# First layer's combination, second layer's norm and the projection's head in one stage

## The chip, the core and the metric

One core of a Trainium2 chip runs the whole program in one launch; everything is float32. The metric is device time in microseconds, the median of three runs of the kernel. Times with a decimal point that are called "at 785.92" and the like are microseconds from the start of the profiled execution's span.

## What is computed

A two-layer trunk over 256 latent tokens `x` and 256 context tokens `ctx`, model width 1024. The change lies around the end of layer 0 and the start of layer 1. Of the reference, that is:

```python
# layer 0, end: two chosen expert rows per token, weighted by their gates
x   = x   + g2x * y_moe[x tokens]
ctx = ctx + g2c * y_moe[ctx tokens]
# layer 1, start
hx = modulate(rmsnorm(x,   norm_g[1, 0]), sh1x, sc1x)    # h * (1 + scale) + shift
hc = modulate(rmsnorm(ctx, norm_g[1, 0]), sh1c, sc1c)
q, k, v, gate, lf, lb = split(h @ w_in)                   # 512+512+1024+1024+16+16 columns
z = lr @ w_gate[d] + b_gate[d]                            # low-rank decay gates, d = 0, 1
mx = silu(c) @ w_mod[1] + b_mod[1]                        # sh1, sc1, g1, sh2, sc2, g2
```

`rmsnorm` divides a token's row by the root of its mean square and multiplies by a row of weights. Each expert row of a token has been written to DRAM (`expert_rows`) by the expert stages, and a table of slots tells where the two of each token lie.

## The kernel before

The 512 tokens are four tiles of 128 tokens (tiles 0 and 1 are `x`, tiles 2 and 3 `ctx`); the residual `X` stays in the on-chip memory with tokens on the partitions. The program is a list of stages (`hybrid_trunk`, the `steps` list). Each stage is one block with a hand-written instruction list for each engine, ordered by semaphores; the next stage's block begins when the one before is done on all engines. So nothing of a later stage starts early, except for transfers that an earlier stage issues for it.

Three stages matter, and one far ahead of them:

- `attention_stage` (layer 0, lines 630 to 847). Its 32 jobs are pipelined over TensorE, VectorE and ScalarE. Beside them it computes the shift and scale of layer 1's first norm: the bias row and four quarters of `w_mod` come over SyncE's queue (`load_bias`, `load_quarter`, lines 203 to 210), `multiply_quarter` multiplies them on TensorE into bank 7 after jobs 4, 9, 14 and 20, and at job 21 ScalarE copies the bank to `part` (line 795) and stores it to DRAM as rows (`store_rows_of_group`, lines 228 to 233). SyncE's queue carries, in this order: the mask, four loads of modulation rows, the bias, four windows of the position bias, the first quarter, two chunks of the output weights, then the other quarters.
- `combine_stage` for layer 0 (lines 1873 to 1915). For each tile: GpSimd gathers the two expert rows of every token (line 1889, two indirect DMAs of 512 KB), ScalarE scales the first by its gate (1904), VectorE adds the second (1913), multiplies by the modulation row `g2` (1914) and adds to `X` (1915). There are two pairs of buffers, so the gathers of tile 2 wait until tile 0 is added. When all rows have landed, SyncE loads the shift and scale rows back from DRAM, broadcast to all partitions (`load_modulation`, 1031 and 1032).
- `norm_stage(T, 1, 0, ...)` (lines 237 to 329, with `split=True`). SyncE loads the norm's weights as a broadcast row (258) and the first two chunks of `gla_w_in` (190). ScalarE squares the four tiles with a sum (272), one square root for all (274), VectorE folds the weights into the scale rows (289), then for each tile multiplies and adds rows of 1024 (313, 315); TensorE transposes the tile (327); ScalarE rounds it to the first part of the split form, `hT[:, 0]` (278), and VectorE takes the rest, `hT[:, 1]` (301).
- `gla_project_stage` (lines 1932 to 2166). A product of two split operands takes three matmuls. SyncE loads the 48 low-rank columns of `gla_w_in` (1988), ScalarE and VectorE split them (2095, 2113), TensorE multiplies them with all of `hT` (24 matmuls, 2010), and then come six chunks `c` of 512 columns, each in eight pieces `k` of 128 rows: ScalarE takes the first part of the weight piece (2059), VectorE the second (2153), TensorE multiplies (2038). Between the pieces stand the decay gates (2023, then VectorE 2142 and 2144) and VectorE's products for the other modulation rows (2128, two after each of the last four pieces of chunk 0) whose weights GpSimd's queue loads (1982). TensorE starts chunk 1 when the four gates of the first direction are through VectorE.

The first layer's own norm (`attn_project_stage`) is already written in another way: rows are only multiplied by the inverse root, transposed, and then shift and scale are applied as one number for each partition (`cols`, 580 to 590), and the parts of `hT` are taken piece by piece beside those of the weights (604 to 610).

## Time and profile before

| | |
|---|---|
| median of three runs | 1431.15 us (1429.54 to 1433.08) |
| the profiled execution | 1425.37 us, its span 1423.5 us |
| mean granted TensorE clock in it | 0.884 |
| busy share of the span: TensorE, VectorE, ScalarE, GpSimd | 79%, 47%, 34%, 7% |
| read from DRAM, written | 328.13 MB, 20.77 MB |

The profiled execution ran 5.8 us below the median of the runs. The shares are averages over stages with different limits, so they say little about one stage. Between 770 and 840 us of the span TensorE does next to nothing: layer 0's last expert matmul ends at 770.06, and the first matmul of layer 1's first chunk starts at 844.50.

### The profile page before, as it was taken

What the parts mean: (1) busy time and instruction counts of PE and PEld (TensorE: products, weight loads), DVE (VectorE), ACT (ScalarE), POOL (GpSimd) and SP (SyncE); (2) the same over time, 40 slices, a digit from 0 to 9 for tenths busy, and PEclk for the clock granted to TensorE, in tenths of its full rate; (3) what the DMA queues carried; (4) which work ended last, traced back from release to release, by engine and by line L of the source; (5) the groups of instructions that cost most, each with busy time, mean ns of one, the idle gap of its engine ahead of it and who ended that gap; (6) DMA issues with size and microseconds to landing.
All of it is one profiled execution on the core that took longest, in us unless ns stands there. A gap on an engine that the chain in (4) does not pass through costs nothing. (4 is left out here: it accounts for less than half of the span.)

```text
span 1423.5 us, 13612 instructions
## 1 busy us (share of the span) xinstructions
PE 1128.8 (79%) x5157; PEld 729.7 (51%) x5157; DVE 671.2 (47%) x1032; ACT 488.8 (34%) x701; POOL 95.6 (7%) x86
## 2 busy tenths in 40 slices
PE   4999987996965799999995068998954499777780
PEld 2677654565434678888884045775522233223230
DVE  1533225445135599888883577754532222111113
ACT  3422223343012567777772234533121010000001
POOL 0000003010001101000000111100000000000001
PEclk9999987897985899999998569999977699999995
DMA  9664327330019689999971756553035699999983
GB/s 371 247 227 178 118 104 289 133 119 3 0 42 381 237 341 395 407 414 415 413 313 54 257 178 235 207 208 118 1 122 212 276 348 390 400 402 399 401 360 111
DMA packets 67953, 349.80 MB, mean 246 GB/s; under 512 B 11304, under 2 KB 15528, under 8 KB 51116
## 3 DMA queue, kind: packets, MB, share of 16 engines
q1 hardware_dynamic: 51182, 299.92, 53.9%
q0 software_dynamic: 10000, 35.93, 7.1%
q10 hardware_dynamic: 6706, 13.07, 2.4%
q8 instruction: 42, 0.69, 0.2%
q14 instruction: 23, 0.19, 0.0%
HBM read 328.13 MB, written 20.77 MB: 245 GB/s over the span
## 5 line engine op out<-in xcount | busy, mean ns | idle before, releaser
L1576 PE MATMUL ps<-upper_split,low_split 128*128 128x512 f32 x768 | 189.2, 400 | 9.4 <-DVE low_split L1712 6.9
L1576 PEld LDWEIGHTS ps<-upper_split,low_split 128*128 128x128 f32 x768 | 146.3, 193 | 41.4 <-DVE low_split L1712 8.2
L488 PE MATMUL ps<-upper_split 128*128 128x512 f32 x576 | 138.6, 399 | 6.3 <-DVE upper_split L594 3.3
L488 PEld LDWEIGHTS ps<-upper_split 128*128 128x128 f32 x576 | 108.7, 191 | 37.7 <-issue 10.8
L1702 DVE TENSOR_TENSOR upper_split<-upper,upper_split 128x2048 fp32r<-128x2048 f32 x48 | 107.6, 2285 | 8.8 <-ACT upper_split L1645 8.8
L2038 PE MATMUL ps<-upper_split 128*128 128x512 f32 x432 | 106.9, 404 | 4.0 <-DVE low L2144 2.4
L1150 PE MATMUL ps<-ring,low 128*64 128x512 f32 x288 | 96.9, 647 | 15.9 <-DMA ring<-moe_w 14.3
L1702 DVE TENSOR_TENSOR ring_split<-ring,upper_split 128x2048 fp32r<-128x2048 f32 x46 | 103.2, 2286 | 8.8 <-ACT upper_split L1645 8.8
L1150 PE MATMUL ps<-upper,low 128*64 128x512 f32 x256 | 87.5, 636 | 20.5 <-DMA ring<-moe_w 12.4
L1645 ACT ACTIVATE upper_split<-upper 128x2048 fp32r<-128x2048 f32 x48 | 89.3, 1908 | 30.8 <-PE ps L1576 25.2
L1645 ACT ACTIVATE upper_split<-ring 128x2048 fp32r<-128x2048 f32 x46 | 85.6, 1908 | 33.0 <-PE ps L1576 33.0
L2038 PEld LDWEIGHTS ps<-upper_split 128*128 128x128 f32 x432 | 81.4, 190 | 30.2 <-issue 8.5
L1358 POOL DMA_INDIRECT low<-h_rows,keep x33 | 43.7, 1326 | 743.7 <-DVE keep L1509 330.9
L327 PE MATMUL ps<-keep,low 128*128 128x128 f32 x80 | 18.2, 403 | 78.1 <-DVE low L315 78.1
L594 DVE TENSOR_TENSOR upper_split<-ring,upper_split 128x512 fp32r<-128x512 f32 x48 | 32.9, 691 | 89.7 <-ACT upper_split L540 89.5
L1202 ACT ACTIVATE low<-ps 128x256 f32<-128x256 f32 x17 | 6.5, 383 | 176.1 <-PE ps L1159 176.1
L1150 PEld LDWEIGHTS ps<-upper,low 128*64 128x64 f32 x256 | 25.4, 146 | 67.1 <-issue 65.9
L2128 DVE SCALAR_TENSOR_TENSOR keep<-ring,keep 128x512 f32<-128x512 f32 x64 | 47.9, 748 | 21.6 <-PE ps L2050 15.8
L327 PEld LDWEIGHTS ps<-keep,low 128*128 128x128 f32 x80 | 14.7, 212 | 82.7 <-DVE low L315 82.7
L936 PE MATMUL ps<-ring,low 128*128 128x512 f32 x128 | 55.1, 592 | 0.0
L540 ACT ACTIVATE upper_split<-ring 128x512 fp32r<-128x512 f32 x48 | 30.0, 630 | 72.8 <-PE ps L488 72.8
L1222 DVE TENSOR_TENSOR low<-ps,low 128x256 f32<-128x256 f32 x17 | 7.2, 424 | 99.6 <-ACT low L1202 99.6
(293 smaller groups left out, 1659.8 us busy)
## 6 DMA issues: line engine op xcount, KB each, us to landing
upper<-moe_w SPq DMA_DIRECT2D x52, 2048.0 KB, 19.2
ring<-moe_w SPq DMA_DIRECT2D x42, 2048.0 KB, 11.3
ring<-w_mod SPq DMA_DIRECT2D x14, 2048.0 KB, 7.8
ring<-w_mod POOLq DMA_DIRECT2D x16, 1024.0 KB, 5.9
ring<-gla_w_in SPq DMA_DIRECT2D x6, 2048.0 KB, 11.1
ring<-att_w_in SPq DMA_DIRECT2D x5, 2048.0 KB, 8.0
low<-moe_w SPq DMA_DIRECT2D x5, 2048.0 KB, 41.4
expert_rows<-low ACTq DMA_DIRECT2D x16, 512.0 KB, 9.9
```

What stands on the lines that cost most here:

```text
L327: ins = pe.transpose(ps[:, 2 * (n % 2) + k // 4, (k % 4) * P:(k % 4 + 1) * P], h_row[:, n % 2, k * P:(k + 1) * P], ident)
L488: ins = pe.matmul(ps[:, g, :], left, right, start=(k == 0 and m == 0), stop=(k == KD - 1 and m == 2))
L540: act.activation(w[:, 0, k, :], raw(c)[:, k, :], ACT.Copy).then_inc(w_high, 1)
L594: dve.tensor_tensor(w[:, 1, k, :], raw(c)[:, k, :], w[:, 0, k, :].bitcast(F32), ALU.subtract).then_inc(w_low, 1)
L936: ins = pe.matmul(ps[:, 4 + m % 4, :], oT[:, k, n * P:(n + 1) * P], w[:, k, :], start=(k == 0), stop=(k == KD - 1))
L1150: ins = pe.matmul(ps[cols, b % 2, :], B.xT[:, b % 2, k, :], w[:, k, :], start=(k == 0), stop=(k == KD - 1))
L1358: pool.indirect_dma_start(T.f(LO, 2, D)[0:blk, e % 2, :], None, T.h2_dram, bass.IndirectOffsetOnAxis(ap=idx, axis=0)).then_inc(S.rows_land ...
L1576: ins = pe.matmul(ps[:, bank, :], tokens[:, part, k * P:(k + 1) * P], high[:, piece * HALF:(piece + 1) * HALF], start=(part == 0 and first ...
L1645: act.activation(high_slot(T, m)[:, at], raw_slot(T, m)[:, at], ACT.Copy).then_inc(S.w_high, 1)
L1702: dve.tensor_tensor(low_slot(T, m)[:, at], raw_slot(T, m)[:, at], high_slot(T, m)[:, at].bitcast(F32), ALU.subtract).then_inc(S.w_low, 1)
L2038: ins = pe.matmul(ps[:, 4 * (c % 2) + n, :], hT[:, b, k, n * P:(n + 1) * P], w[:, a, k, :], start=(k == 0 and m == 0), stop=(k == KD - 1 a ...
L2128: ins = dve.scalar_tensor_tensor(to, rows_of_w[:, h, k % 4, :], silu[:, 0, k:k + 1], bias[:, m % 2, :] if k == 0 else to, ALU.mult, ALU.add)
```

## The change

- In `gla_project_stage` GpSimd first issues all eight gathers, into eight buffers; there is one semaphore for each tile. `combine_stage` and `norm_stage` for that place are gone from the list of stages.
- VectorE and ScalarE go tile by tile: a tile's combination, its sum of squares, its root, its multiplication by the inverse root (now on ScalarE), TensorE's transposes of it, ScalarE's copy of them.
- Shift and scale are columns. In the attention stage TensorE turns them out of `part` with four small matmuls after job 24, VectorE copies them and folds in the norm's weights after job 26. The weights come as columns by a DMA in SyncE's queue, behind the bias. The four stores of the rows, their loads and the row of weights are gone.
- In chunk 0 each piece `k` of `hT` is modulated (VectorE, two instructions), rounded (ScalarE) and taken the rest of (VectorE) beside the weight piece `k`; the low-rank matmuls of piece `k` wait for it.
- Chunk 0 of `gla_w_in` and the low-rank columns are loaded as soon as all gathers have landed; GpSimd's zeroing and weight loads wait for the last tile's addition.

```diff
@@ attention_stage, SyncE
                 load_bias(T, sp, 1, 0, mod_bias_landed)
+                sp.dma_start(f(KEEP + K_GCOL, KD), t["norm_g"][1, 0, :].rearrange("(k p) -> p k", p=P), allow_slow_non_contiguous=True).then_inc(gcol_landed, 16)
                 for hp in range(4):
@@ attention_stage, TensorE
+                    if j == 24:
+                        pe.wait_ge(part_ready, 1)
+                        for b in range(4):
+                            ins = pe.matmul(ps[:, 7, 8 * b:8 * b + 8], part[:, b * P:(b + 1) * P],
+                                            ident.rearrange("p (g r) -> p g r", r=32)[:, :, 0:2], start=True, stop=True)
+                        ins.then_inc(cols_psum, 1)
@@ attention_stage, ScalarE
                         act.activation(part, ps[:, 7, :], ACT.Copy).then_inc(part_ready, 1)
-                        act.wait_ge(part_ready, 1)
-                        store_rows_of_group(T, act, part, 1, 0, row_stored)
-                act.wait_ge(row_stored, 64)
@@ attention_stage, VectorE
+                    if j == 26:
+                        cols, g_col = f(KEEP + K_COLS, 2, 2 * KD), f(KEEP + K_GCOL, KD)
+                        dve.wait_ge(cols_psum, 1)
+                        then(dve.tensor_copy(cols.rearrange("p v (g b) -> p v g b", b=4),
+                                             ps[:, 7, 0:32].rearrange("p (b g v) -> p v g b", g=4, v=2)))
+                        dve.wait_ge(gcol_landed, 16)
+                        then(dve.scalar_tensor_tensor(cols[:, :, KD:2 * KD], cols[:, :, KD:2 * KD], 1.0, bc(g_col, 1, (P, 2, KD)), ALU.add, ALU.mult))
@@ gla_project_stage, GpSimd
+                for n in range(NT):
+                    for m in range(2):
+                        pool.indirect_dma_start(y[:, n, m, :], None, T.y_dram,
+                                                bass.IndirectOffsetOnAxis(ap=slots[:, m, n:n + 1], axis=0)).then_inc(T.y_landed[n], 16)
+                pool.wait_ge(tile_done, NT)
                 pool.memset(bias, 0.0).then_inc(zeroed, 1)
@@ gla_project_stage, SyncE
+                for n in range(NT):
+                    sp.wait_ge(T.y_landed[n], 32)
+                T.load_chunks(sp, ("in", 1, 0), {})
@@ gla_project_stage, TensorE
+                for n in range(NT):
+                    pe.wait_ge(xn_ready, n + 1)
+                    if n >= 2:
+                        pe.wait_ge(xn_evac, n - 1)
+                    for k in range(KD):
+                        ins = pe.transpose(ps[:, 2 * (n % 2) + k // 4, (k % 4) * P:(k % 4 + 1) * P], y[:, n, 0, k * P:(k + 1) * P], ident)
+                    ins.then_inc(xn_psum, 1)
+                pe.wait_ge(xn_evac, NT)
                 pe.wait_ge(lr_low, 1)
                 parts = ((0, 0), (1, 0), (0, 1))
                 for k in range(KD):
+                    pe.wait_ge(h_low, k + 1)
@@ gla_project_stage, ScalarE
+                def scale(n):
+                    act.wait_ge(T.y_landed[n], 32)
+                    act.activation(y[:, n, 0, :], y[:, n, 0, :], ACT.Copy, scale=gates[:, 0, n:n + 1]).then_inc(scaled, 1)
+                def evacuate_xn(n):
...
+                scale(0)
+                scale(1)
+                for n in range(NT):
+                    act.wait_ge(tile_done, n + 1)
+                    act.activation(y[:, n, 0, :], X[:, n, :], ACT.Square, accum_out=ss[:, n:n + 1]).then_inc(ss_ready, 1)
+                    if n + 2 < NT:
+                        scale(n + 2)
+                    act.wait_ge(var_ready, n + 1)
+                    act.activation(rstd[:, n:n + 1], ss[:, n:n + 1], ACT.Sqrt).then_inc(std_ready, 1)
+                    if n >= 1:
+                        evacuate_xn(n - 1)
+                    act.wait_ge(rstd_ready, n + 1)
+                    act.activation(y[:, n, 0, :], X[:, n, :], ACT.Copy, scale=rstd[:, n:n + 1]).then_inc(xn_ready, 1)
+                evacuate_xn(NT - 1)
                 def high(c):
                     for k in range(KD):
+                        if c == 0:
+                            act.wait_ge(h_ready, k + 1)
+                            act.activation(hT[:, 0, k, :], xnT[:, k, :], ACT.Copy).then_inc(h_high, 1)
@@ gla_project_stage, VectorE
+                def update(n):
...
+                def root(n):
...
+                def modulate(k):
+                    for v_, tokens in enumerate((slice(0, SEQ), slice(SEQ, NT * P))):
+                        ins = dve.tensor_scalar(xnT[:, k, tokens], xnT[:, k, tokens], cols[:, v_, KD + k:KD + k + 1], cols[:, v_, k:k + 1],
+                                                ALU.mult, ALU.add)
+                    ins.then_inc(h_ready, 1)
+                update(0)
+                for n in range(NT):
+                    if n + 1 < NT:
+                        update(n + 1)
+                    root(n)
                 dve.wait_ge(lr_high, 1)
                 dve.tensor_tensor(w_lr2[:, 1], w_lr, w_lr2[:, 0].bitcast(F32), ALU.subtract).then_inc(lr_low, 1)
+                dve.wait_ge(xn_evac, NT)
+                modulate(0)
                 for c in range(6):
                     for k in range(KD):
+                        if c == 0:
+                            if k + 1 < KD:
+                                modulate(k + 1)
+                            dve.wait_ge(h_high, k + 1)
+                            dve.tensor_tensor(hT[:, 1, k, :], xnT[:, k, :], hT[:, 0, k, :].bitcast(F32), ALU.subtract).then_inc(h_low, 1)
                         dve.wait_ge(w_high, KD * c + k + 1)
@@ hybrid_trunk
-            lambda: combine_stage(T, 0, NT, lambda sp: load_modulation(T, sp)),
-            lambda: norm_stage(T, 1, 0, every, lambda sp: T.load_chunks(sp, ("in", 1, 1), {}), False, split=True),
             lambda: gla_project_stage(T),
```

(`update` and `root` are the combination's three VectorE instructions and the norm's two, for one tile; `evacuate_xn` is two copies out of the transposes' banks.)

Three places of the order in which the engines run their instructions. First ScalarE's between the expert stages and the projection; before, with `upper` and `low` as areas of the on-chip memory, `ps` the matmul banks and `keep` the area of the residual:

```order
277 L1904 ACTIVATE upper<-upper,keep 128x1024 x4
278 L1882 UNCONDITIONAL_BRANCH
279 L269 UNCONDITIONAL_BRANCH
280 L272 ACTIVATE low,upper<-keep 128x1024 x4
281 L274 ACT_TABLE_LOAD
282 L274 ACTIVATE upper<-upper 128x4
283 L278 ACTIVATE upper_split<-ps 128x4x128 x8
```

and now, up to the second tile's multiplication by its inverse root (line 2112; line 2091 is the scaling by the gate, 2104 the square, 2108 the root, 2096 the copy of the transposes):

```order
276 L2091 ACTIVATE low<-low,keep 128x1024 x2
277 L2104 ACTIVATE low,upper<-keep 128x1024
278 L2091 ACTIVATE low<-low,keep 128x1024
279 L2108 ACT_TABLE_LOAD
280 L2108 ACTIVATE upper<-upper 128x1
281 L2112 ACTIVATE low<-keep,upper 128x1024
282 L2104 ACTIVATE low,upper<-keep 128x1024
283 L2091 ACTIVATE low<-low,keep 128x1024
284 L2108 ACTIVATE upper<-upper 128x1
285 L2096 ACTIVATE upper<-ps 128x4x128 x2
286 L2112 ACTIVATE low<-keep,upper 128x1024
```

The four tiles are no longer done step by step together: each tile passes through all steps, there is still one table load, and two stage boundaries (the branches) are gone from between them.

Second, VectorE's chunk 0 before (line 2113 is the low-rank columns, 2153 the weight piece, 2128 a product for the modulation rows):

```order
484 L2113 TENSOR_TENSOR upper_split<-upper,upper_split 128x384
485 L2153 TENSOR_TENSOR upper_split<-ring,upper_split 128x512 x5
486 L2128 SCALAR_TENSOR_TENSOR keep<-ring,keep 128x512 x2
487 L2153 TENSOR_TENSOR upper_split<-ring,upper_split 128x512
488 L2128 SCALAR_TENSOR_TENSOR keep<-ring,keep 128x512 x2
```

and now (2194 modulates a piece of `hT`, 2248 takes its rest, 2250 that of the weight piece, 2220 is the product):

```order
476 L2204 TENSOR_TENSOR upper_split<-upper,upper_split 128x384
477 L2194 TENSOR_SCALAR upper<-upper,keep 128x256 x4
478 L2248 TENSOR_TENSOR upper_split<-upper,upper_split 128x512
479 L2250 TENSOR_TENSOR upper_split<-ring,upper_split 128x512
...
489 L2194 TENSOR_SCALAR upper<-upper,keep 128x256 x2
490 L2248 TENSOR_TENSOR upper_split<-upper,upper_split 128x512
491 L2250 TENSOR_TENSOR upper_split<-ring,upper_split 128x512
492 L2220 SCALAR_TENSOR_TENSOR keep<-ring,keep 128x512 x2
```

Each piece has three more instructions on VectorE, and the products stand between the last pieces of `hT`.

Third, SyncE's queue in the attention stage now (line 667 is the new load, 206 the first quarter):

```order
35 L210 DMA upper<-b_mod 1x2048
36 L667 DMA keep<-norm_g 128x8x1
37 L678 DMA upper<-na_window 128x2x256 x4
38 L206 DMA ring<-w_mod 128x2x2048
39 L190 DMA ring<-att_w_out 128x8x512 x2
```

The new load, 8 single elements for each of 128 partitions, stands ahead of the windows and the first quarter; nothing else moved in that queue.

## Rows read from the trace of the kernel before

**Rows 1.** The page's 40 slices: granted TensorE clock, in tenths

```profile
PEclk9999987897985899999998569999977699999995
```

**Rows 2.** Windows (start:end, length, busy us with counts, PEclk, DMA share, GB/s)

```profile
817.00:832.00 15.00, 7.87 (x32) 6.27 (x32) 12.20 (x15) 4.34 (x8) 0.00 (x0) 0.50 0.32 118
...
841.00:842.00 1.00, 1.00 (x6) 0.56 (x5) 0.96 (x2) 0.00 (x0) 0.00 (x0) 0.98 1.03 393
```

**Rows 3.** Timeline, combination: start, us, engine, line [idle before, releaser]

```profile
778.85 0.94 POOL L1889 DMA_INDIRECT upper<-expert_rows,keep  x1 [80.59 <-issue]
...
785.92 1.15 ACT L1904 ACTIVATE upper<-upper,keep 128x1024 f32<-128x1024 f32 x1 [14.80 <-DMA upper<-expert_rows,keep]
787.10 1.28 DVE L1913 SCALAR_TENSOR_TENSOR upper<-upper,keep 128x1024 f32<-128x1024 f32 x1 [24.23 <-ACT upper L1904]
...
789.68 1.23 DVE L1915 TENSOR_TENSOR keep<-keep,upper 128x1024 f32<-128x1024 f32 x1
...
791.17 1.74 POOL L1889 DMA_INDIRECT upper<-expert_rows,keep  x1 [7.66 <-DVE keep L1915]
...
805.90 1.23 DVE L1915 TENSOR_TENSOR keep<-keep,upper 128x1024 f32<-128x1024 f32 x1
```

**Rows 4.** Timeline, norm stage

```profile
807.42 1.06 ACT L272 ACTIVATE low<-keep 128x1024 f32<-128x1024 f32 x1 [4.70 <-PEq L1882]
...
811.61 2.36 DVE L289 SCALAR_TENSOR_TENSOR upper<-upper,low 128x1024 f32<-128x1024 f32 x2 [4.49 <-DMA low<-norm_g]
...
814.01 0.17 DVE L292 TENSOR_SCALAR upper<-upper 128x4 f32<-128x4 f32 x1
...
814.45 0.18 DVE L294 RECIPROCAL upper<-upper 128x4 f32<-128x4 f32 x1 [0.27 <-ACT upper L274]
...
817.26 1.97 PE L327 MATMUL ps<-keep,low 128*128 128x128 f32 x8 [47.20 <-DVE low L315]
...
819.26 1.08 ACT L278 ACTIVATE upper_split<-ps 128x512 fp32r<-128x512 f32 x2 [4.85 <-PE ps L327]
```

**Rows 5.** Timeline, head of the projection up to the second chunk

```profile
835.95 0.52 ACT L2095 ACTIVATE upper_split<-upper 128x384 fp32r<-128x384 f32 x1 [5.03 <-DMA upper<-gla_w_in]
...
837.12 7.54 PE L2010 MATMUL ps<-upper_split 128*48 128x512 f32 x24 [7.32 <-DVE upper_split L2113]
...
844.50 4.27 PE L2038 MATMUL ps<-upper_split 128*128 128x512 f32 x18
...
846.90 1.54 DVE L2128 SCALAR_TENSOR_TENSOR keep<-ring,keep 128x512 f32<-128x512 f32 x2
...
848.35 0.68 DVE L2153 TENSOR_TENSOR upper_split<-ring,upper_split 128x512 fp32r<-128x512 f32 x1
...
851.33 1.12 PE L2023 MATMUL ps<-low 17*128 17x512 f32 x2
...
862.27 0.69 DVE L2144 SCALAR_TENSOR_TENSOR low<-keep,ps 128x512 f32<-128x512 f32 x1
...
863.01 5.73 PE L2038 MATMUL ps<-upper_split 128*128 128x512 f32 x24 [2.35 <-DVE low L2144]
```

**Rows 6.** Timeline, first layer: columns turned, then pieces modulated and split

```profile
33.34 1.06 PE L469 MATMUL ps<-keep,upper 128*128 128x8 f32 x8 [0.72 <-ACT upper L528]
...
34.87 1.38 DVE L588 TENSOR_SCALAR low<-low,keep 128x256 f32<-128x256 f32 x4
...
36.30 0.69 DVE L609 TENSOR_TENSOR upper_split<-low,upper_split 128x512 fp32r<-128x512 f32 x1
...
40.01 0.68 DVE L609 TENSOR_TENSOR upper_split<-low,upper_split 128x512 fp32r<-128x512 f32 x1
```

**Rows 7.** Timeline, attention stage: TensorE at the first quarter

```profile
225.23 1.93 PE L220 MATMUL ps<-upper,keep 1*32 1x512 f32 x8 [1.91 <-DMA ring<-w_mod]
```

**Rows 8.** Instructions of line 504: first layer's load of norm weights as columns

```profile
DMA to landing us min/median/max: 26.7/26.7/26.7
```

**Rows 9.** Instructions of line 1988: the two loads of low-rank columns

```profile
DMA to landing us min/median/max: 2.4/2.7/3.0
```

More of the change, by code:

```diff
@@ L120, in __init__ @@
         self.rows_landed = [ctx.enter_context(nc.semaphore(f"rows_landed{h}")) for h in range(2)]
-        self.y_landed = [ctx.enter_context(nc.semaphore(f"y_landed{h}")) for h in range(2)]
+        self.y_landed = [ctx.enter_context(nc.semaphore(f"y_landed{n}")) for n in range(NT)]
         self.chunks, self.ids, landed = [], {}, [0] * 3
@@ L1889, in _ @@
                         pool.indirect_dma_start(y[:, n % 2, m, :], None, T.y_dram,
-                                                bass.IndirectOffsetOnAxis(ap=slot[:, m, n:n + 1], axis=0)).then_inc(y_landed[n % 2], 16)
+                                                bass.IndirectOffsetOnAxis(ap=slot[:, m, n:n + 1], axis=0)).then_inc(y_landed[n], 16)
             @block.sync
             def _(sp):
-                for half in y_landed:
-                    sp.wait_ge(half, before + 32 * (nt // 2))
+                for n in range(nt):
+                    sp.wait_ge(y_landed[n], before + 32)
                 load_to(sp)
@@ L1947, in gla_project_stage @@
     rows_of_w = T.slot(2).rearrange("p (h k) n -> p h k n", h=2)
+    X, y, xnT = f(XR, NT, D), f(LO, NT, 2, D), f(HI + 4 * D, KD, NT * P)
+    ss, rstd = f(MOD + 10 * D - 2 * NT, NT), f(MOD + 10 * D - NT, NT)
+    gates, slots = f(KEEP + K_GATE, 2, NT), f(KEEP + K_SLOT, 2, NT).bitcast(U32)
+    cols = f(KEEP + K_COLS, 2, 2 * KD)
+    ident = f(KEEP + K_ID, P)
     pieces = [(m, k) for m in range(len(GLA_SUMS)) for k in range(KD)]
```

33 lines of the change are left out of this document (25 added, 8 removed).

## Prediction, written before the changed kernel was run

> **What bounds the kernel now.** I read the 40 slices first. The clock line shows where TensorE rests: it is granted half speed in the 23rd slice (783 to 818 us) and little more in the next [rows 1]. So around the seam of the two layers the matmul engine is not the limit; a chain of small steps is. Then the timeline of that stretch. In the combination the reader is to see a wait in its middle: the fifth gather sits 7.66 us until VectorE has freed a buffer [rows 3]. From the first scaling at 785.92 to the last addition (805.90 + 1.23 = 807.13) the four tiles take 21.2 us, of which VectorE works 4 x 3.81 = 15.2 (787.10 to 789.68 + 1.23 = 790.91 for one tile). In the norm stage [rows 4] everything starts anew: VectorE waits 4.49 us for a row of weights that was asked for only when the stage began, and TensorE's first transpose comes at 817.26. The head of the projection [rows 5] begins with another load, for which ScalarE waits 5.03 us; the 24 low-rank matmuls start at 837.12, the first chunk at 844.50. At 863.01, before the second chunk, TensorE waits 2.35 us for VectorE's last decay gate. These are the places where time can be won; from there on every stage starts from its predecessor's end, and I know of no fixed event later, so a shift at 863 should reach the end whole.
>
> **The change, step by step** (positions on the old trace's clock).
>
> *Combination.* The first gathers are issued as before, so the first scaling stays at 785.92. The buffers no longer make the gathers wait: they follow each other, and tiles 2 and 3 land while VectorE is busy with tiles 0 and 1. VectorE now runs without a pause, but two roots lie between the updates. A root, from the first to the last VectorE instruction, is 814.01 to 814.45 + 0.18, with its hand-offs 0.65 [rows 4]. So 787.10 + 4 x 3.81 + 2 x 0.65 = 803.6 for the last addition: 3.5 earlier.
>
> *Norm.* After it ScalarE is the chain, because tile 2 still needs its square root and all that follows. With 0.4 for root 2, 1.1 for a copy of transposes (1.08), 1.15 for multiplying a row by a column (ScalarE's scaling, [rows 3]), 1.15 for the square of tile 3 (1.06 and the reading of its sum), and TensorE's 1.97 for eight transposes: 804.0 + 1.1 + 1.15 = 806.3 for tile 2's rows; square of tile 3 until 807.45, its root until 808.1; tile 2's transposes end at 808.3, their copy at 809.4; tile 3's rows at 810.55, its transposes at 812.6, the last copy at 813.7. The table load for the root falls into a wait of ScalarE, and the loads of weights are under way since 794; nothing waits for them.
>
> *Head.* The low-rank columns are split after that (0.52, then 0.56): 814.9. Then VectorE's pace decides. The first layer does the same work: from the first modulation to the first rest 36.30 - 34.87 = 1.43, then (40.01 - 36.30) / 2 = 1.85 for each piece [rows 6]. The last four pieces of chunk 0 also carry two products each, which lengthen a piece by 848.35 - 846.90 = 1.45 [rows 5]. So the fifth rest starts at 814.9 + 1.43 + 4 x 1.85 = 823.7, the eighth three pieces of 3.3 later, less 0.6 as there is no ninth modulation: 833.0, done at 833.7. Three low-rank matmuls remain, at half clock 0.44 each (24 took 7.54; 15 of them at the full-speed 4.27 / 18 = 0.24 leave 4.0 for nine): **835.0 against 844.5, 9.5 earlier**.
>
> *Clock.* Before, the low-rank matmuls ran without a gap, and the granted clock stood near full in 841 to 842 [rows 2]. Now they come in threes, 1.3 us in each 1.85 to 3.3 us, and transposes with gaps between them left it at 0.50 through 817 to 832 [rows 2]. So I take it that the first chunk starts at half speed and pays for nine matmuls, as the low-rank ones did: 9 x 0.2 = 1.8. TensorE is then 7.7 earlier at the old 851.33, that is at 843.6, and ends the chunk at 853. But the second chunk waits for VectorE's fourth gate. From 843.6: ScalarE 0.65 and VectorE 0.6 for piece 3, two gates of 1.3 each, a product 0.65, piece 4 0.6, the third gate 1.3, two products 1.45, piece 5 0.6, the fourth gate 1.3: 853.7, against 862.27 + 0.69 = 862.96. The wait of 2.35 shrinks to about 0.7, and the net of the seam is **9.2 us earlier**. GpSimd's zeroing and weight loads move behind the last addition, to 804; they started at 833 before, so the products lose nothing.
>
> *Attention.* ScalarE loses four stores; it waits for TensorE there, so 0. TensorE, whose matmuls are dense in the late jobs, gets four small ones: 1.06 in the first layer [rows 6], and I add it whole, **+1.1**. VectorE's two small steps lie in its waits. The new load of columns stands ahead of the first quarter in SyncE's queue, and TensorE already waits 1.91 us for that quarter [rows 7], so what the load takes is paid in full. The trace has no such load in this queue. Nearest are the low-rank columns, two loads with 2048 short runs together, which landed 2.4 and 3.0 us after issue [rows 9]: half the runs, at most 1.5, at least 0. I take **+0.8**. The other end is the same load in the first layer, on ScalarE's queue beside heavy traffic: 26.7 us to land [rows 8]. The Trainium skill speaks against it ("DMA: Bandwidth & Descriptors", Rules for kernel authors): a strided last dimension becomes one descriptor for each element and should be made contiguous. By that rule the 4 KB cost 1024 descriptors, which is the reason to keep the long landing as a rival.
>
> **Sum.** -9.2 + 1.1 + 0.8 = -7.3 us. The profiled execution, 1425.37, would become 1418.1; the median of the runs lies 5.8 higher, at 1431.15, and I forecast for it **1423.9**.
>
> **Rivals.**
> - *The columns hold up the quarter (slower).* If descriptors of one element pass the queue as slowly as in the first layer, the first quarter lands up to 26.7 - 2.7 = 24 us later and TensorE's wait of 1.91 grows by that. For it: 26.7 [rows 8], and a wait already there [rows 7]. Against: there the load shared the engines with another queue's large transfers, here it stands in line alone. The net is zero at a delay of 8.1 us (9.2 - 1.1); at 24 it is 1431.15 + 15.9 = 1447. By the Trainium skill ("DMA: Bandwidth & Descriptors", Queues, rings and completion order) an engine alternates between queues packet by packet, which would make the 26.7 a cost of sharing; no run here shows that yet.
> - *The clock stays down through the first chunk (no gain).* Its matmuls are broken by gates. All 48 at half speed cost 48 x 0.2 = 9.6 instead of 1.8: TensorE ends the chunk at 861, the seam gives 2, and with 1.9 of cost nothing is left: 1431. Against: its first 18 are as unbroken as the low-rank ones were, and with those it rose.
> - *The clock is up already (more gain).* If the low-rank matmuls in threes suffice, the 1.8 are not paid, the gates come 1.8 sooner, and the seam gives 11: 1422.
> - *Less than said.* ScalarE's chain through four tiles has a dozen hand-offs; if each costs 0.2 more, the seam gives 7 and the sum is -5: 1426.
>
> **How the numbers follow.** A measurement of this kernel can tell 0.3%, 4.3 us, from no change. The forecast case has 0.55, the clock already up 0.15, less than said 0.12 (two thirds of it still over 4.3 us), the clock down 0.08, the slow columns 0.10 (with delays from 5 us on, the short ones ending within 0.3%). Faster by over 0.3%: 0.55 less 0.03 for its own low edge, 0.15, 0.08 = 0.75. Within: 0.03 + 0.04 + 0.08, and 0.02 of the short delays = 0.17. Slower: 0.08. The range takes the clock already up with no cost for the columns (1431.15 - 11.1 + 1.1 = 1421.1) and the seam at 6.5 with 2.6 of cost (1427.3), each widened by the 1.6 us that the runs lie off their median: 1419.5 to 1429.0.
>
> **What would show it.** In the new profile: eight gathers within 11 us; no wait of VectorE between the four updates but the roots, the last near 803.6; the last copy of transposes near 814; the eighth rest near 833.7 and chunk 0's first matmul near 835, at 0.50 granted; the second chunk about 9 us earlier. In the attention stage TensorE's wait for the first quarter grows from 1.91 to under 4, and its end comes about 2 us later. Wrong: a wait for the quarter over 8; a half clock up to the second chunk; transposes that wait on ScalarE for more than the copies; gathers that land more than 4 us apart.

## The result, and the profile after

The change made the kernel faster by more than forecast. It was timed in three comparisons, the last two of them as experiments; each ratio is of the changed kernel's runs to runs of the kernel before on the same chip.

| comparison | before, median us (runs) | changed, median us (runs) | ratio, 95% interval |
|---|---|---|---|
| first | 1430.98 (5) | 1415.54 (5) | 0.9903 [0.9878, 0.9928] |
| first repeat | 1427.89 (23) | 1418.28 (6) | 0.9917 [0.9898, 0.9937] |
| second repeat | 1428.27 (12) | 1417.57 (7) | 0.9923 [0.9894, 0.9951] |

The three intervals share 0.9898 to 0.9928; their mean, 0.9914, is 12 us off 1428. The forecast was 7.2 off 1431.15, ending at 1423.9 with 1419.5 as its low edge. So the direction was right and the size too small. The profiled execution of the changed kernel took 1415.54 us, which is also the median of its five runs; its span is 1413.6.

The page of the changed kernel, the clock line of the 40 slices, which answers to [rows 1]; the 23rd and 24th slice are still the slow ones, at 5 and 7 tenths:

```profile
PEclk9999987898985899999998579999976599999995
```

Windows of the changed kernel (start:end, length, busy us with counts of PE, PEld, DVE, ACT and POOL, PEclk, DMA share, GB/s), from the first modulation to the second chunk. VectorE is busy for 18.78 of 19 us in the first, and the granted clock comes to 1.00 only in the third; they answer to [rows 2]:

```profile
813.00:832.00 19.00, 11.08 (x24) 3.54 (x25) 18.78 (x37) 8.91 (x16) 0.79 (x1) 0.59 0.29 102
832.00:838.00 6.00, 6.00 (x20) 4.56 (x20) 3.04 (x6) 2.60 (x5) 1.26 (x2) 0.74 0.91 326
838.00:850.00 12.00, 11.69 (x38) 6.22 (x37) 10.54 (x17) 5.31 (x8) 0.78 (x1) 1.00 0.68 238
```

Timeline of the changed kernel, some of GpSimd's gathers, three of ScalarE's four scalings and its last copy of transposes, which answer to [rows 3]. No gather waits for a buffer any more, and only the zeroing waits for the last addition:

```profile
778.18 0.94 POOL L1992 DMA_INDIRECT low<-expert_rows,keep  x1 [80.87 <-issue]
...
783.14 0.94 POOL L1992 DMA_INDIRECT low<-expert_rows,keep  x1 [0.30 <-issue]
...
787.73 0.95 POOL L1992 DMA_INDIRECT low<-expert_rows,keep  x1 [0.30 <-issue]
801.50 0.95 POOL L1995 MEMSET keep<- 128x1024 f32 x1 [12.82 <-DVE keep L2184]
...
784.15 1.15 ACT L2091 ACTIVATE low<-low,keep 128x1024 f32<-128x1024 f32 x1 [13.71 <-DMA low<-expert_rows,keep]
787.62 1.15 ACT L2091 ACTIVATE low<-low,keep 128x1024 f32<-128x1024 f32 x1 [2.33 <-DMA low<-expert_rows,keep]
...
795.67 1.14 ACT L2091 ACTIVATE low<-low,keep 128x1024 f32<-128x1024 f32 x1
...
809.99 1.09 ACT L2096 ACTIVATE upper<-ps 128x512 f32<-128x512 f32 x2 [2.06 <-PE ps L2037]
```

The same timeline, VectorE: the updates of the first two tiles, the two roots between updates, the last addition, the rest of the low-rank columns, and the first and the eighth rest of `hT`. They answer to [rows 3 to 5]:

```profile
785.33 1.28 DVE L2182 SCALAR_TENSOR_TENSOR low<-low,keep 128x1024 f32<-128x1024 f32 x1 [23.41 <-ACT low L2091]
...
789.05 1.28 DVE L2182 SCALAR_TENSOR_TENSOR low<-low,keep 128x1024 f32<-128x1024 f32 x1
...
792.76 0.15 DVE L2188 TENSOR_SCALAR upper<-upper 128x1 f32<-128x1 f32 x1
793.38 0.16 DVE L2190 RECIPROCAL upper<-upper 128x1 f32<-128x1 f32 x1 [0.47 <-ACT upper L2108]
793.46 1.27 DVE L2182 SCALAR_TENSOR_TENSOR low<-low,keep 128x1024 f32<-128x1024 f32 x1
...
797.16 0.14 DVE L2188 TENSOR_SCALAR upper<-upper 128x1 f32<-128x1 f32 x1
797.58 0.16 DVE L2190 RECIPROCAL upper<-upper 128x1 f32<-128x1 f32 x1 [0.27 <-ACT upper L2108]
797.66 1.27 DVE L2182 SCALAR_TENSOR_TENSOR low<-low,keep 128x1024 f32<-128x1024 f32 x1
...
800.22 1.22 DVE L2184 TENSOR_TENSOR keep<-keep,low 128x1024 f32<-128x1024 f32 x1
...
811.51 0.56 DVE L2204 TENSOR_TENSOR upper_split<-upper,upper_split 128x384 fp32r<-128x384 f32 x1 [6.11 <-ACT upper_split L2159]
...
813.48 0.69 DVE L2248 TENSOR_TENSOR upper_split<-upper,upper_split 128x512 fp32r<-128x512 f32 x1
...
830.13 0.68 DVE L2248 TENSOR_TENSOR upper_split<-upper,upper_split 128x512 fp32r<-128x512 f32 x1
```

The four updates follow one another with nothing but two roots between them, of which the first takes 0.70 (792.76 to 793.46; ScalarE's table load, 791.85 to 793.13, falls into it) and the second 0.50. The last addition ends at 801.44 (forecast 803.6), the last copy of transposes at 811.08 (813.7), the eighth rest at 830.81 (833.7). TensorE began chunk 0 at 832.18 (835.0), 18 matmuls of it taking 5.61 against 4.27 before. The second chunk's row answers to the last of [rows 5]; the start is 12.5 earlier than 863.01 where 9.2 was forecast:

```profile
850.48 1.89 PE L2073 MATMUL ps<-upper_split 128*128 128x512 f32 x7 [0.79 <-DVE low L2236]
```

In the attention stage TensorE's wait for the first quarter, which answers to [rows 7], is 3.90 us, within the 4 that the prediction named:

```profile
226.49 1.93 PE L220 MATMUL ps<-upper,keep 1*32 1x512 f32 x8 [3.90 <-DMA ring<-w_mod]
```

But the stage after attention begins no later (TensorE's first step there at 350.50 against 350.43), where 1.9 was forecast. And the pair of traces lies 9.9 us apart, while the ratios of the three comparisons stand for 11.0 to 13.9. So two sizes needed an explanation, the seam's and the attention stage's, and a difference between traces and runs.

Three measures serve below. The **seam** is the time from the first gather's start to the second chunk's first matmul: 863.01 - 778.85 = 84.16 before, 850.48 - 778.18 = 72.30 after. The **attention stage** is the time from its first matmul (the first scores, at 202.18 before and 202.82 after) to the first matmul of the stage behind it. The **rest** is the time from the second chunk to ScalarE's last step. All three are differences of starts, each within one trace, so a shift that came from earlier stages drops out. A **three** below is the three low-rank matmuls of one piece.

### The profile page after: what moved, and what is told of

Its sections match the earlier page's. It is cut to its first block and busy times, and to the rows that moved or that the text cites. A ratio compares the mean times of both kernels' runs of the same rounds, so it can differ in the third digit from the quotient of the medians.

```text
span 1413.6 us, 13629 instructions
## 1 busy us (share of the span) xinstructions
PE 1134.3 (80%) x5165; PEld 729.8 (52%) x5165; DVE 666.5 (47%) x1046; ACT 498.1 (35%) x716; POOL 94.3 (7%) x86
## 5 line engine op out<-in xcount | busy, mean ns | idle before, releaser
L2073 PEld LDWEIGHTS ps<-upper_split 128*128 128x128 f32 x432 | 82.7, 193 | 28.9 <-issue 10.5
L540 ACT ACTIVATE upper_split<-ring 128x512 fp32r<-128x512 f32 x48 | 30.0, 630 | 73.0 <-PE ps L488 73.0
L1161 PEld LDWEIGHTS ps<-ring,low 128*64 128x64 f32 x288 | 28.2, 149 | 49.0 <-issue 46.3
L2123 ACT ACTIVATE upper_split<-ring 128x512 fp32r<-128x512 f32 x48 | 29.8, 628 | 60.4 <-PE ps L2073 60.4
## 6 DMA issues: line engine op xcount, KB each, us to landing
ring<-moe_w SPq DMA_DIRECT2D x42, 2048.0 KB, 11.6
expert_rows<-low ACTq DMA_DIRECT2D x16, 512.0 KB, 10.5
```

The lines of the kernel that those rows point to most:

```text
L540: act.activation(w[:, 0, k, :], raw(c)[:, k, :], ACT.Copy).then_inc(w_high, 1)
L1161: ins = pe.matmul(ps[cols, b % 2, :], B.xT[:, b % 2, k, :], w[:, k, :], start=(k == 0), stop=(k == KD - 1))
L2073: ins = pe.matmul(ps[:, 4 * (c % 2) + n, :], hT[:, b, k, n * P:(n + 1) * P], w[:, a, k, :], start=(k == 0 and m == 0), stop=(k == KD - 1 a ...
L2123: act.activation(w[:, 0, k, :], T.chunk(("in", 1, c))[:, k, :], ACT.Copy).then_inc(w_high, 1)
```

## The experiments

**The changed kernel again** (no edit).

> The changed kernel once more, unaltered, in more rounds. Two readings of the result so far: the pair of profiled executions lies 9.9 us apart, the medians of the runs 14 to 15. If the pair tells the size of the change (theory A), more runs bring the ratio to about 0.993 (-10 us). If the profiled execution of before was a quick one and the change is worth more (theory B), the ratio stays near 0.990 (-14 us) and the executions of each kernel scatter by 4 us or more about their median.

Measured: ratio 0.9917 [0.9898, 0.9937]; the six runs lie between 1412.17 and 1419.83, those with a mean granted clock of 0.889 to 0.891 at 1412 to 1418, those with 0.881 to 0.884 at 1419 to 1420. The seam came again (72.65); the attention stage took 149.99 against 147.68 in the first trace. TensorE's wait for the quarter was 1.90. Theory A's 0.993 lies inside the interval and B's 0.990 too, so this run alone does not choose; that two executions of one kernel, with no edit between them, differ by 2.3 us in this stage shows how much one pair of traces can mislead. The window 250 to 270 us, first of the trace of the changed kernel, then of this run, shows what differs, the granted clock:

```profile
250.00:270.00 20.00, 17.16 (x90) 0.88 0.28 106
```

```profile
250.00:270.00 20.00, 17.25 (x67) 0.71 0.29 106
```

The columns are those of the windows above, for TensorE alone. In 20 us it ran 90 matmuls at a clock of 0.88, and 67 at 0.71, with the same busy time.

**The attention part alone**, put into the kernel before:

```diff
+ sp.dma_start(f(KEEP + K_GCOL, KD), t["norm_g"][1, 0, :].rearrange("(k p) -> p k", p=P), allow_slow_non_contiguous=True).then_inc(gcol_landed, 16)
...
+ if j == 24:
+     pe.wait_ge(part_ready, 1)
+     for b in range(4):
+         ins = pe.matmul(ps[:, 7, 8 * b:8 * b + 8], part[:, b * P:(b + 1) * P],
...
+ if j == 26:
...
+     dve.wait_ge(gcol_landed, 16)
...
```

> The kernel before plus the attention part alone (the load of the norm weights as columns in SyncE's queue ahead of the first quarter, four TensorE matmuls, two VectorE steps; the four stores of rows and the old stages after them stay). The prediction's term says +1.9 us over before (+1.1 for the matmuls, +0.8 for the load): ratio 1.0013. The pair of traces says that the stage gives it back before its end: 0, ratio 1.000 within 0.002. The rival that would account for the rest of the gain: something in this part (the quarter landing later, TensorE's clock) is itself worth some 4 us: ratio 0.997.

Measured: ratio 1.0007 [0.9989, 1.0025], that is +1.0 us, 2.6 either way. It excludes the rival (0.997) and can't tell 1.9 from 0. Its trace has the attention stage at 150.00, against 148.25 before and 148.59 and 148.71 in the two later traces without the part.

**The load of columns later**, in the changed kernel: the line is taken out ahead of SyncE's loop and put behind the first quarter and the two chunks that follow it.

```diff
- sp.dma_start(f(KEEP + K_GCOL, KD), t["norm_g"][1, 0, :].rearrange("(k p) -> p k", p=P), allow_slow_non_contiguous=True).then_inc(gcol_landed, 16)
...
  T.load_chunks(sp, ("out", 0, 1), {})
+ sp.dma_start(f(KEEP + K_GCOL, KD), t["norm_g"][1, 0, :].rearrange("(k p) -> p k", p=P), allow_slow_non_contiguous=True).then_inc(gcol_landed, 16)
```

> The changed kernel with the load of the norm weights as columns moved in SyncE's queue behind the first quarter and the two chunks that follow it. TensorE's wait for the first quarter falls from 3.90 back to about 1.9 us. If that wait is on the path to the end (the prediction's step), the time falls by about 1 to 2 us against the changed kernel. If the stage takes a late quarter up again (its end came 0.6 earlier in the trace after, not later), the end of the attention stage and the time stay where they are, within the 0.2% of the interval. The rival of long landings: a load of 11 us behind the quarter holds up the next quarters instead, and the time rises.

Measured: ratio 0.9936 [0.9921, 0.9952], no gain. The quarter's matmuls start 22.38 us after the stage's first matmul; with the load ahead they start 22.93 to 23.67 after it (nine traces), without the load 22.89 to 23.05 (three). So the load ahead costs the quarter 0.4 us on average, and in this one trace moving it away gave about a microsecond at that point. At the stage's end no such gain can be told: 149.68 is the shortest of the six traces with the part at a like clock, but the other five scatter over 149.99 to 150.66. Whether the stage absorbs the shift is not shown.

**Two tiles' gathers at once**, in the changed kernel:

```diff
  for n in range(NT):
+     if n >= 2:
+         pool.wait_ge(tile_done, n - 1)
      for m in range(2):
```

> The changed kernel, but the gathers of tile n wait for the last addition of tile n-2, as before; the rest (norm, transposes and head in one stage) unchanged. The prediction gave the gathers 3.5 us (last addition 803.6 against 807.1); the trace after shows 801.4, so 5.7. Expected: the fifth gather waits to about 789, its tile lands some 7 us later, the last addition comes about 805 and the second chunk some 4 us later than in the changed kernel: +4 us, ratio to before 0.993. Rival: the ScalarE steps that now follow one another (root, rows, copies) set the end of the stage and hide the gathers: under +1 us.

Measured: ratio 0.9958 [0.9940, 0.9977], median 1423.26, 5.0 above the first repeat. The seam is 80.00 against 72.65. That is 7.4 instead of 4. The last addition comes 6.3 later relative to the first gather (30.18 against 23.87), and the other 1.0 is the clock in chunk 0, whose first 18 matmuls took 6.39 against 5.35. Rows of this run, the fifth gather, then ScalarE, then VectorE:

```profile
790.31 1.74 POOL L1994 DMA_INDIRECT low<-expert_rows,keep  x1 [6.97 <-DVE keep L2186]
```

```profile
798.10 1.15 ACT L2093 ACTIVATE low<-low,keep 128x1024 f32<-128x1024 f32 x1 [6.88 <-DMA low<-expert_rows,keep]
799.26 1.28 ACT L2110 ACT_TABLE_LOAD   x1
```

```profile
793.67 0.15 DVE L2190 TENSOR_SCALAR upper<-upper 128x1 f32<-128x1 f32 x1
800.79 0.16 DVE L2192 RECIPROCAL upper<-upper 128x1 f32<-128x1 f32 x1 [6.98 <-ACT upper L2110]
```

ScalarE's order has the scaling of tile 2 ahead of the square root of tile 0. With tile 2 late, ScalarE stands at the scaling until 798.10, the root waits behind it, and VectorE waits 6.98 us for a root whose inputs had been there since 793.8. Not all of that is the root's: tile 2's scaled rows are there only at 799.25, and VectorE would have waited for them in any case. Its update of tile 2 starts at 800.87, so the root and its table load behind the late scaling cost 1.6 us. By that much the merged order pays more for a late tile than the old one, in which no root was due.

**The kernel before again** (no edit, one run).

> The kernel before, unaltered, for a second trace of it. Four traces with the second layer's new or old head lie 556 to 559 us from the second chunk's start to the last step, the profiled execution of before 554.0. If that one was quick by chance in the second layer (theory B), the second trace shows about 556.5 there, and the same 84 us from the first gather to the second chunk (84.2 in the first trace). If the old layout is itself quicker later on (theory A), 554 comes again.

Measured: 1425.87 us, seam 84.47, rest 554.7. The seam of the old order hardly moves: 84.16 and 84.47 in two traces of it, 84.74 in the run with the attention part. The rest is neither 554.0 nor 556.5; over all traces it is 554.0 to 556.8 with the old head and 555.2 to 559.8 with the new one. The ranges overlap; whether the second layer gives a microsecond back is left open. Both traced executions of the kernel before are 2.0 to 5.6 us quicker than the medians of its runs (1425.4 and 1425.9 against 1427.9 to 1431.0).

**The gathers alone**, in the kernel before (first layer only, four pairs of buffers):

```diff
- y = f(HI, 2, 2, D)
+ nb = NT if i == 0 else 2
+ y = f(LO if i == 0 else HI, nb, 2, D)
...
- if n >= 2:
+ if n >= nb:
```

> The kernel before with one part of the change: in the first layer's combination all eight gathers follow one another, into four buffers for the tiles instead of two; norm, projection's head and attention as before. The prediction's way of counting (busy times of 3.81 us for a tile) puts the last addition at 787.10 + 4 x 3.81 = 802.3, 4.8 earlier than 807.13; counted from start to start (3.72, as the trace after shows) it is 802.0, 5.1 earlier. Nothing later waits for a fixed event, so the second chunk and the end come 5 us earlier: ratio 0.9965. Rival: the gathers share the DMA engines, the later tiles land too late for VectorE and the gain is under 3 us.

Measured: ratio 0.9951 [0.9935, 0.9968], 7.0 us with 2.4 either way; seam 78.97, that is 5.5 less than the mean of the three with the old order (84.46). The last addition ends 22.87 after the first gather, against 28.28. Rows of VectorE, the first instruction of tile 2's update and the last addition; nothing is waited for:

```profile
796.24 1.28 DVE L1914 SCALAR_TENSOR_TENSOR low<-low,keep 128x1024 f32<-128x1024 f32 x1
...
802.52 1.22 DVE L1916 TENSOR_TENSOR keep<-keep,low 128x1024 f32<-128x1024 f32 x1
```

The last four gathers took 6.0 to 6.4 us from issue to landing, against 4.8 to 6.1 in two traces of the kernel before, so they did slow each other a little. But a tile's scaling began every 2.5 us, and VectorE takes 3.7 for a tile: they landed soon enough, and the rival is out.

**Products out of chunk 0**, in the changed kernel (the table of which modulation products stand beside which piece of which chunk, and of when their sums are taken up):

```diff
- beside = [[0] * 4 + [2] * 4, [1] * 4 + [2] * 4, [2] * 4 + [1] * 4, [2] * KD, [1] * KD, [1] * KD]
- total_at = {(1, 1): 0, (1, 5): 1, (2, 2): 2, (2, 5): 3, (3, 1): 4, (3, 5): 5, (5, 1): 6, (5, 5): 7}
- kept_by = {2: 2, 3: 4}
+ beside = [[0] * KD, [1] * 4 + [2] * 4, [2] * 4 + [1] * 4, [2] * KD, [2] * KD, [1] * KD]
+ total_at = {(1, 5): 0, (2, 2): 1, (2, 5): 2, (3, 1): 3, (3, 5): 4, (4, 4): 5, (5, 1): 6, (5, 5): 7}
+ kept_by = {2: 1, 3: 3}
```

> The changed kernel with the eight products of the modulation sums that VectorE does beside chunk 0 put into chunks 1 to 4 (a table of three lines). If VectorE sets the pace of the head, as the prediction has it, the last three pieces of the low-rank columns come at 1.85 instead of 3.3 us each: the eighth rest and the first chunk start 4.4 us earlier, and if the moved products find idle time of VectorE later the time falls by 4 us against the changed kernel (ratio to before 0.989). Rival: the products and the gates then meet in chunk 1, the second chunk waits for VectorE again, and half or all of it is given back.

Measured: ratio 0.9873 [0.9843, 0.9903], median 1410.9; seam 66.83, 5.8 less than the first repeat. Rows of its TensorE: the clock came up at the fourth three, so chunk 0 started at full speed too, and the rival's wait before the second chunk did not grow (0.79 in the changed kernel):

```profile
818.79 1.51 PE L2045 MATMUL ps<-upper_split 128*48 128x512 f32 x3 [0.33 <-DVE upper_split L2248]
820.64 0.89 PE L2045 MATMUL ps<-upper_split 128*48 128x512 f32 x3 [0.34 <-DVE upper_split L2248]
...
827.39 0.89 PE L2045 MATMUL ps<-upper_split 128*48 128x512 f32 x3 [0.30 <-DVE upper_split L2248]
828.12 4.27 PE L2073 MATMUL ps<-upper_split 128*128 128x512 f32 x18
...
845.06 5.78 PE L2073 MATMUL ps<-upper_split 128*128 128x512 f32 x24 [0.78 <-DVE low L2236]
```

VectorE does set the pace of the head: 4.7 of the 5.8 are there when chunk 0 starts (828.12 - 778.23 = 49.89 against 54.61), where 4.4 was expected; the rest is the clock, 18 matmuls in 4.27 instead of 5.35.

**TensorE kept busy**, in the changed kernel; the first call stands behind each tile's transposes, the second behind each three but the last:

```diff
+ def keep_busy(times):
+     for _ in range(times):
+         pe.matmul(ps[:, 5, 0:P], ident, ident, start=True, stop=True)
...
+ keep_busy(6)
...
+ if k + 1 < KD:
+     keep_busy(2 if k < 4 else 5)
```

> The changed kernel with work added that computes nothing used: small matmuls (128 x 128 into a bank that is not in use) behind each tile's transposes and between the threes of low-rank matmuls, in TensorE's waits. If it is the pauses that keep the granted clock at 0.50 there, the threes take 0.75 instead of 1.5 us and the first 18 matmuls of chunk 0 take 4.3 instead of 5.6: 2 us less at the second chunk and at the end (ratio 0.990 against 0.9917). If the clock stays down all the same, the added matmuls only delay the threes, and the time stays or rises by up to 1 us.

Measured: ratio 0.9884 [0.9863, 0.9904]; seam 69.16, 3.1 to 4.9 less than the four traces of the unaltered or nearly unaltered order (72.30 to 74.04). Two of its rows, the last three and chunk 0, both at full speed, against 1.52 and 5.61 in the changed kernel (seven of whose eight threes took 1.48 to 1.52, the fifth 0.89):

```profile
827.10 0.91 PE L2050 MATMUL ps<-upper_split 128*48 128x512 f32 x3 [0.64 <-DVE upper_split L2255]
827.84 4.26 PE L2080 MATMUL ps<-upper_split 128*128 128x512 f32 x18
```

So the pauses kept the clock down, as the prediction took it, and the penalty was real. The gain in the seam is larger than the 2 us expected, because the transposes of the last two tiles ran at full speed as well (1.09 for eight instead of 1.97), which took 1.6 off the way from the last addition to the last copy (8.04 against 9.63). The attention stage took 143.95 in this trace; the edit does not touch it, so the profiled execution's own time does not tell what the edit is worth.

**The changed kernel a third time** (no edit).

> The changed kernel once more, unaltered, beside the next two. The accounting of the traces so far: the seam gives 11.8 us (84.2 to 72.5 us from the first gather to the second chunk), the attention part costs 0 to 2 (run alone: +1.0 by its ratio, 2.6 either way). So 10 to 12 us, ratio 0.9915 to 0.993. The rival, a gain that only the runs show and no trace (the first comparison gave 13.9): ratio 0.990 or less. The length of the attention stage scatters with TensorE's clock, 147 to 151 us in the traces so far.

Measured: ratio 0.9923 [0.9894, 0.9951]; runs from 1412.22 to 1425.57, the profiled one the slowest. Its attention stage took 150.55, its seam 74.04, its rest 559.8, the sum of the three 8 us above the first trace. In the seam the difference, 1.7, is 1.0 of later gathers (first scaling 7.19 after the first gather against 5.97) and 0.7 of clock: 18 matmuls of chunk 0 took 6.32 against 5.61.

```profile
838.38 6.32 PE L2073 MATMUL ps<-upper_split 128*128 128x512 f32 x18
```

**Four splits early**, on top of the moved products (in chunk 0's own loop the first four are left out):

```diff
+ EARLY_W = 4
...
+ T.wait_chunk(act, ("in", 1, 0))
+ for k in range(EARLY_W):
+     act.activation(w[:, 0, k, :], T.chunk(("in", 1, 0))[:, k, :], ACT.Copy).then_inc(w_high, 1)
  evacuate_xn(NT - 1)
...
+ for k in range(EARLY_W):
+     dve.wait_ge(w_high, k + 1)
+     dve.tensor_tensor(w[:, 1, k, :], T.chunk(("in", 1, 0))[:, k, :], w[:, 0, k, :].bitcast(F32), ALU.subtract).then_inc(w_low, 1)
  dve.wait_ge(lr_high, 1)
...
```

> The changed kernel with the products moved out of chunk 0 (as in the run before with that edit), and in addition the first four of the eight splits of chunk 0's weights moved ahead of the last copy of transposes: ScalarE and VectorE wait there 2.1 and 6.1 us. If VectorE's pace sets the head, its first four pieces go at 1.25 instead of 1.85 us: 2.4 us less from the first gather to the second chunk, 64.4 instead of 66.8, and the time 2.4 below that run (ratio to before 0.9855). Rival: the four splits hold up the last copy of transposes on ScalarE (its 2.1 us are just filled) and VectorE waits as long as it saves: 66.8 again.

Measured: ratio 0.9870 [0.9839, 0.9901], median 1408.17, the lowest of all; seam 63.87, 3.0 less than with the products alone. Of these, 2.5 lie between the last copy and chunk 0 (13.71 against 16.18), where 2.4 was expected; the rest is gathers that landed 0.5 sooner. The four splits fill ScalarE's wait to the tenth and the last copy is not held up; rows of ScalarE and VectorE:

```profile
806.51 2.19 ACT L2116 ACTIVATE upper_split<-ring 128x512 fp32r<-128x512 f32 x4
808.68 1.08 ACT L2097 ACTIVATE upper<-ps 128x512 f32<-128x512 f32 x2
...
807.17 2.50 DVE L2211 TENSOR_TENSOR upper_split<-ring,upper_split 128x512 fp32r<-128x512 f32 x4 [3.07 <-ACT upper_split L2116]
...
812.11 0.69 DVE L2257 TENSOR_TENSOR upper_split<-upper,upper_split 128x512 fp32r<-128x512 f32 x1
...
813.37 0.68 DVE L2257 TENSOR_TENSOR upper_split<-upper,upper_split 128x512 fp32r<-128x512 f32 x1
```

Pieces now come at 813.37 - 812.11 = 1.26. In time the step beyond the moved products is not resolved (0.9870 against 0.9873); in the seam it is.

**Both, and TensorE kept busy.**

> The last kernel with the small unused matmuls in TensorE's waits as well. With the products gone the clock rose by itself at the fourth three of low-rank matmuls, so the added work has only the first threes and the transposes to speed up: 0.5 to 1 us less from the first gather to the second chunk than without it, and under 0.1% in the time. If instead it is the clock that still bounds the head, 2 us or more.

Measured: ratio 0.9888 [0.9860, 0.9916], seam 64.44. The transposes gained 0.8 on the way from the last addition to the last copy (8.83 against 9.63), but from there to chunk 0 1.4 was lost (15.13 against 13.71). Rows of TensorE, some of the added matmuls and the three behind them:

```profile
821.67 1.28 PE L2035 MATMUL ps<-keep 128*128 128x128 f32 x10
822.70 0.94 PE L2051 MATMUL ps<-upper_split 128*48 128x512 f32 x3
```

The three waits for no other engine, only for the added matmuls ahead of it: they no longer fit into the pauses and hold up the work. One trace each, and in time the two versions are not told apart (0.9888 against 0.9870).

## Why the prediction was too small

**Combination.** The mechanism was right, the size short. It put the last addition 24.75 after the first gather; the four traces of the new order have 23.26 to 24.29. Two things make it up. Tile 0's two gathers landed sooner (first scaling at 5.97 to 7.19, mean 6.6, taken as 7.07): scatter. And the step "787.10 + 4 x 3.81 + 2 x 0.65" counted durations where starts should be counted: a tile's update was measured to the *end* of its last instruction, but the next update starts 0.09 before that (785.33 to 789.05 is 3.72, and so was the same pair before). A root between updates costs 0.50 (797.16 to 797.66), not 0.65, but for the one with the table load in it, 0.70 in the first trace. From the first scaling to the last addition it is 17.1 to 17.3, not 17.7. The Trainium skill says the same of such rows ("Perfetto Trace Analysis", Optimizing Scalar/DVE Operations): part of a profiled instruction, the acknowledgement of its writes, overlaps the next one. The trace agrees that the rows overlap, by 0.09 here.

**Norm.** From the last addition to the last copy 10.1 was forecast, 9.6 measured in all four traces. Again ends were taken for starts: ScalarE's multiplication of a row shows 1.15, and its next instruction starts after 1.04.

**Head.** 21.3 forecast from the last copy to chunk 0, 21.1 measured: the pace of 1.85 and 3.3 us for a piece held exactly, and the moved products, worth 4.7 there, show that VectorE sets it. (0.1 of the difference is a slip: 813.7 with 0.52 and 0.56 is 814.8, not 814.9.)

**Clock.** Taken as 1.8 for the first chunk; 18 matmuls took 5.35 to 6.32 against 4.27, that is 1.1 to 2.1. From chunk 0 to the second chunk it makes 18.0 to 19.0 where 18.7 was forecast. Of that forecast 0.35 is a slip in adding up: the steps listed from 843.6 to the fourth gate's end sum to 9.75, so to 853.35 and not to 853.7, and by its own steps the prediction had a seam of 9.6. The rival "the clock is up already" was wrong for this order and came true when the products left.

The seam therefore fell from 84.2 to 84.7 (three traces) to 72.3 to 74.0 (four), on average by 11.6, where the prediction had 9.2. **This is the term that was mis-sized**, by 2.4, and the four lines above account for 2.0 of it: 0.5 for the landing, 0.5 for updates and roots, 0.5 for the norm, 0.2 for the head and 0.3 for chunk 0, which is about the slip; another 0.3 lies in the profiled execution of before, which had the shortest seam of its three.

**Attention.** Taken as +1.9 and added whole. The windows over the stage show three executions without the part at a granted clock of 0.82 (148.25 to 148.71 us), six with it at 0.83 to 0.84 (149.68 to 150.66) and four with it at 0.86 to 0.87 (143.95 to 147.68). Three of them, with TensorE's columns alone (the clock is the 0.82, 0.84 and 0.87): the kernel before, that kernel with the part alone, and the run with TensorE kept busy:

```profile
202.18:350.43 148.25, 123.32 (x664) 0.82 0.42 155
```

```profile
202.98:352.98 150.00, 122.81 (x673) 0.84 0.42 154
```

```profile
202.89:346.84 143.95, 118.17 (x673) 0.87 0.43 160
```

So at nearly the same clock the stage is 1.7 longer with the part, close to the forecast (the four small matmuls themselves took 1.01 where 1.1 was put); but in four of ten executions the stage ran at a higher clock and that gave it back and more, and the mean over all is 148.5 with the part and 148.5 without. The run with the part alone says +1.0, 2.6 either way. So the work was sized about rightly, and **the term was too large by 0.2 to 1.9**, 0.2 at a like clock and 1.9 in the mean over all, as the sum took the clock as fixed. Why the clock was higher in those four, and whether the part makes that likelier, stays open.

**Columns.** The load landed 10.5 to 11.7 us after issue in the nine traces that have it ahead of the windows, not 1.5. The rule of the Trainium skill that a strided last dimension becomes one descriptor for each element ("DMA: Bandwidth & Descriptors", Rules for kernel authors) spoke for a slow load. The trace agrees: between 200 and 240 us the changed kernel moved 1233 packets of under 512 bytes, the kernel before 206, and the 4 KB took 11 us. The rival built on it fell all the same, as the loads behind it in the queue were not held up by that time: the quarter came 0.4 later, where 0.8 was forecast.

**The sum.** -11.6 and between 0 and +1.7 make -9.9 to -11.6, ratio 0.9919 to 0.9931: in the middle of the two repeats' intervals, and around the upper end of the first one's, in which the five runs of the changed kernel lie at 1409.74 to 1418.2. Of the 8.4 us between forecast and first median, the two terms account for 2.6 to 4.3, and another 2.0 to 2.7 are that median against those of the repeats. The rest, 1.4 to 3.8, is about the size of what the base was off: the forecast was taken from 1431.15, the median of three runs, and in the later comparisons the kernel before had medians of 1427.9 to 1429.3. Why the traces of the kernel before are quicker than its runs, their records don't show.

The parts do not add: the gathers alone gave 5.5 in the seam, the merged stage with two tiles at once 84.5 - 80.0 = 4.5, both together 11.6. With late tiles the merged order pays the 1.6 for the root behind the late scaling, and the one trace of it also had a slower chunk 0 than most (6.39 for 18 matmuls, against 5.35 to 6.32).

## What to carry to other kernels

Build a chain from the starts of successive instructions, not from their durations: a tenth of a microsecond for each hand-off came to about 1 us in a chain of a dozen. When stages merge, look at which engine's order puts a step that needs late data ahead of one that needs none, and at which work beside the new chain can leave it; here three lines of a table gave another 5.8 us of seam. Judge a stage by its own length in several traces, as one pair of executions of this kernel can differ by 10 us with no edit at all.

## What the runs showed of the hardware

- TensorE's granted clock differs between executions of one kernel in the same stretch (0.88 and 0.71 from 250 to 270 us): the attention stage of the same code took 147.7, 150.0 and 150.6 us, and the time was 1409.7 to 1425.6 over 18 runs of the changed kernel. The repeats with a mean clock of 0.888 or more took 1412 to 1418.
- Small matmuls whose results nobody reads, placed in the pauses, brought the clock up: threes of low-rank matmuls from the fourth on in 0.9 instead of 1.5 us, eight transposes in 1.09 instead of 1.97. Where they outgrew the pauses they delayed the work instead, by 1.4 us.
- A 4 KB load with runs of one element took 10.5 to 11.7 us to land where it stands in SyncE's queue, and 16.3 us (with 5.91 for its issue) when it was placed behind larger loads.
- Eight gathers of 128 rows issued back to back, 1.24 us apart, took 4.1 to 6.4 us each to land, the last four 6.0 to 6.4 against 4.8 to 6.1 with the pause in the middle: in the kernel before with that edit alone the four scalings began 6.75, 10.09, 12.59 and 15.10 us after the first gather.
